# A product-key expert layer: 24 instead of 16 V rows as TensorE products inside the spreading, the last eight on TensorE too, the closing norms shared with GpSimd

### Which function is being tuned?

```python
def _peer(h, peer_wq, peer_subkeys, peer_u, peer_v):      # h: 512 tokens x 1024
    q = (t @ peer_wq).reshape(ntok, 8, 2, 128)
    s = jnp.einsum('thpd,hpnd->thpn', q, peer_subkeys)    # 128 keys per half
    s1, i1 = lax.top_k(s[:, :, 0], 16)
    s2, i2 = lax.top_k(s[:, :, 1], 16)
    cand = (s1[..., :, None] + s2[..., None, :]).reshape(ntok, 8, 256)
    top, pos = lax.top_k(cand, 16)                        # 16 experts of 16384 per head
    idx, gate = ..., jax.nn.softmax(top, axis=-1)
    def block(args):                                      # 128 tokens
        u = peer_u[ib]
        a = jax.nn.gelu(jnp.einsum('thkd,td->thk', u, tb), approximate=False)
        return jnp.einsum('thk,thkd->td', gb * a, peer_v[ib])
...
x1 = layernorm(alpha * x + (1 + gate1) * y_mix, ln1_g, ln1_b)   # after conv and gated attention
h2 = x1 * (1 + scale2) + shift2
out = layernorm(alpha * x1 + (1 + gate2) * _peer(h2, ...), ln2_g, ln2_b)
```

### What was edited?

Inside the spreading TensorE now takes the 24 V rows 120 to 143 (heads' groups 7 and 8, so sums in both pb and pa), with 48 half rows placed one by one over 62 groups of four tokens; their gathers beyond the first three are issued once row 155's gather of peer_u has been. The eight dots of rows 144 to 151 ahead of the spreading come without a V row. The reload of x1, gate2 and the norm parameters becomes seven transfers four blocks apart. The last eight V rows (248 to 255) are done by TensorE after the dense blocks, into pc, with diagonals that ScalarE makes; VectorE adds the sum. The closing norms go in the order of blocks 0, 2, 3, 1; GpSimd multiplies and adds the norm parameters for the first three.

```diff
@@ -35,6 +35,7 @@
 RS = 4
 LAG = 24
 DR = 6
+TAIL_T = 8
 LOWEST = -3.0e38
...
@@ -184,7 +185,8 @@
 
         x1r = big[:, 0:4096].rearrange("p (b d) -> p b d", b=NB)
         gate2r, ln2g, ln2b = (big[:, 4096 + D * i:4096 + D * (i + 1)] for i in range(3))
-        ln2t = [big[:, 7168:8192], big[:, 8192:9216]]
+        ln2t = [big[:, 7168 + D * i:7168 + D * (i + 1)] for i in range(NB)]
+        tail_diag = big[:, 7168 + NB * D:7168 + NB * D + TAIL_T * P].rearrange("p (s n) -> p s n", s=TAIL_T)
 
         sc_d = dram("scores_d", [HEADS, NB, P, 2 * NKEYS])
         x1_d = dram("x1_d", [NB, P, D])
...
@@ -324,6 +330,10 @@
 
         TAIL = TOPK * NF - LAG
 
+
+        LAST_T = TOPK * NF - TAIL_T
+        ln2_order = [0, 2, 3, 1]
+
         def v_slot(row):
             if row < TAIL:
                 return v_ring[:, row % RV, :], s_v[row % RV], row // RV + 1
...
@@ -337,9 +347,16 @@
         SPREAD_AT = TOPK * 9 + 8
 
 
-        BY_TENSOR = range(SPREAD_AT - LAG, SPREAD_AT - TOPK // 2)
-        row_half_at = {2 + 3 * k + half: (row, half) for k, row in enumerate(BY_TENSOR) for half in range(2)}
-        WITHIN = BY_TENSOR[0] // TOPK
+
+        BY_TENSOR = range(SPREAD_AT - LAG - 8, SPREAD_AT - TOPK // 2)
+        HALVES_IN = DT // 4 - 2
+        row_halves = {}
+        for k in range(2 * len(BY_TENSOR)):
+            row_halves.setdefault(1 + k * HALVES_IN // (2 * len(BY_TENSOR)), []).append((BY_TENSOR[k // 2], k % 2))
+        first_of = [min(r for r in BY_TENSOR if r // TOPK % 2 == b) for b in range(2)]
+        last_of = [max(r for r in BY_TENSOR if r // TOPK % 2 == b) for b in range(2)]
+
+        LATE = BY_TENSOR[-1] // TOPK
 
 
         WT = 256
...
@@ -496,15 +513,22 @@
                 else:
                     e = (i - NKEYS) * NKEYS
                     sp.dma_start(stream[i % RS], peer_v[e:e + NKEYS, :]).then_inc(s_s[i % RS], 16)
-                if i == NKEYS + 64:
-                    sp.dma_start(x1r[:, :, :], x1_d.rearrange("b p d -> p b d")).then_inc(s_tail, 16)
+                for b in range(NB):
+                    if i == NKEYS + 64 + 4 * b:
+                        sp.dma_start(x1r[:, b, :], x1_d[b]).then_inc(s_tail, 16)
+                if i == NKEYS + 80:
                     sp.dma_start(gate2r, gate2_d).then_inc(s_tail, 16)
+                if i == NKEYS + 84:
                     sp.dma_start(ln2g, ln2_g.partition_broadcast(P)).then_inc(s_tail, 16)
+                if i == NKEYS + 88:
                     sp.dma_start(ln2b, ln2_b.partition_broadcast(P)).then_inc(s_tail, 16)
-            for b in range(NB):
+            for p_, b in enumerate(ln2_order):
                 for half in range(2):
                     cols = slice(D // 2 * half, D // 2 * (half + 1))
-                    sp.wait_ge(s_fin, 2 * b + half + 1)
+                    if p_ < NB - 1:
+                        sp.wait_ge(s_finp, 2 * p_ + half + 1)
+                    else:
+                        sp.wait_ge(s_fin, half + 1)
                     sp.dma_start(out[0, b * P:(b + 1) * P, cols], x1r[:, b, cols]).then_inc(s_out, 16)
             sp.wait_ge(s_out, 16 * 2 * NB)
...
@@ -558,7 +582,10 @@
                     pool.wait_ge(s_vu, max(r for r in range(TAIL) if r % RV == k - RU) + 1)
                     pool.nop(nofuse=True)
                 elif k >= 0:
-                    pool.wait_ge(s_vu, row - RU - RV + 1)
+                    if row - RU - RV < LAST_T:
+                        pool.wait_ge(s_vu, row - RU - RV + 1)
+                    else:
+                        pool.wait_ge(s_vp, row - RU - RV - LAST_T + 1)
                     pool.nop(nofuse=True)
                 elif row >= RV:
                     pool.wait_ge(s_vu, row - RV + 1)
...
@@ -614,12 +641,19 @@
                 if n < NF:
                     gather_u(n, s)
                 if row == SPREAD_AT + RU - 1:
-                    for v_row in range(row - LAG, BY_TENSOR[-1] + 1):
+                    for v_row in BY_TENSOR[RV:]:
                         gather_v(*divmod(v_row, TOPK))
-                elif row >= LAG and not SPREAD_AT + RU <= row <= BY_TENSOR[-1] + LAG:
+                elif row >= LAG and row - LAG not in BY_TENSOR[RV:]:
                     gather_v(*divmod(row - LAG, TOPK))
                 if 3 <= n <= 5 and s % 4 == 1:
                     x1(*divmod(4 * (n - 3) + s // 4, 3))
+            for p_, b in enumerate(ln2_order[:-1]):
+                pool.wait_ge(s_nm, p_ + 1)
+                for half in range(2):
+                    cols = slice(D // 2 * half, D // 2 * (half + 1))
+                    times(ln2t[p_][:, cols], ln2t[p_][:, cols], ln2g[:, cols])
+                    pool.drain()
+                    plus(x1r[:, b, cols], ln2t[p_][:, cols], ln2b[:, cols]).then_inc(s_finp, 1)
 
 
         @block.scalar
...
@@ -847,10 +881,13 @@
                 hot = hot1[q % 2][:, i, :]
                 nc.scalar.activation(hot, hot, ACT.Identity, bias=0.0,
                                      scale=turned_[:, 2, t:t + 1]).then_inc(s_ga, 1)
-                if i == 3 and row_half_at.get(q + 1, (0, 1))[1] == 0:
-                    row = row_half_at[q + 1][0]
+                for row, half in row_halves.get(q + 1, []) if i == 3 else []:
+                    if half == 1:
+                        continue
+                    if row == TOPK * LATE:
+                        act.wait_ge(s_w8, 1)
                     if row == BY_TENSOR[0]:
-                        act.wait_ge(s_w8, 1)
+                        act.wait_ge(s_vu, row)
                     if row >= BY_TENSOR[0] + 2:
                         act.wait_ge(s_vu, row - 1)
                     n, s = divmod(row, TOPK)
...
@@ -858,12 +895,18 @@
                                          scale=expof[:, n % 4, s:s + 1]).then_inc(s_dg, 1)
             for n in range(SPREAD_AT // TOPK, NF):
                 bundle(n)
-            for b in range(NB):
-                act.wait_ge(s_lv, NB + b + 1)
-                nc.scalar.activation(stds[:, b % 2:b % 2 + 1], mvs[:, b % 2, 1:2], ACT.Sqrt).then_inc(s_ls, 1)
-                act.wait_ge(s_lr, b + 1)
-                nc.scalar.activation(ln2t[b % 2], ln2t[b % 2], ACT.Identity, bias=shifts[:, b % 2:b % 2 + 1],
-                                     scale=rstds[:, b % 2:b % 2 + 1]).then_inc(s_nm, 1)
+            act.wait_ge(s_wl, 1)
+            act.wait_ge(s_blk, NKEYS + 64)
+            for k in range(TAIL_T):
+                n, s = divmod(LAST_T + k, TOPK)
+                nc.scalar.activation(tail_diag[:, k, :], ident[:, :], ACT.Identity, bias=0.0,
+                                     scale=expof[:, n % 4, s:s + 1]).then_inc(s_dt, 1)
+            for p_ in range(NB):
+                act.wait_ge(s_lv, NB + p_ + 1)
+                nc.scalar.activation(stds[:, p_:p_ + 1], mvs[:, p_, 1:2], ACT.Sqrt).then_inc(s_ls, 1)
+                act.wait_ge(s_lr, p_ + 1)
+                nc.scalar.activation(ln2t[p_], ln2t[p_], ACT.Identity, bias=shifts[:, p_:p_ + 1],
+                                     scale=rstds[:, p_:p_ + 1]).then_inc(s_nm, 1)
 
 
         @block.vector
...
@@ -1170,7 +1213,7 @@
                         dot(n, s)
                     row = TOPK * n + s - LAG
                     if row >= 0 and row not in BY_TENSOR:
-                        if row % TOPK == 0:
+                        if row % TOPK == 0 and row // TOPK < NF - 1:
                             weights(row // TOPK)
                         weigh(row // TOPK, row % TOPK)
                     if s == TOPK // 2:
...
@@ -1198,11 +1241,13 @@
                         nc.vector.tensor_tensor(hot2[q % 2], iota[:, :].unsqueeze(1).to_broadcast(four),
                                                 turned_[:, 1, 4 * q:4 * q + 4].unsqueeze(2).to_broadcast(four),
                                                 ALU.is_equal).then_inc(s_ohv, 1)
-                    if q == 0:
-                        weights(WITHIN)
+                    if q == 2:
+                        weights(LATE)
                         nc.vector.nop(nofuse=True).then_inc(s_w8, 1)
-                    if q == DT // 4 - 6:
-                        add_rows(WITHIN % 2, BY_TENSOR[-1] + 1)
+                    if q == DT // 4 - 20:
+                        add_rows(1 - LATE % 2, TOPK * LATE)
+                    if q == DT // 4:
+                        add_rows(LATE % 2, BY_TENSOR[-1] + 1)
                     if q >= 2:
                         done = q - 2
                         dve.wait_ge(s_gt, 4 * done + 4)
...
@@ -1210,9 +1255,9 @@
                         nc.vector.tensor_tensor(part_, part_, bank[4 + done % 4].rearrange("p (t i) -> p i t", t=4),
                                                 ALU.mult).then_inc(s_wm, 1)
 
-            def normalise2(b, y):
-
-                ln_t, i = ln2t[b % 2], b % 2
+            def normalise2(p_, y):
+
+                b, ln_t = ln2_order[p_], ln2t[p_]
                 dve.drain()
                 nc.vector.tensor_tensor(ln_t, y, gate2r, ALU.mult)
```

(71 more changed lines are left out.)

### What did one profiled run look like?

One profiled execution on the slowest core, in us unless ns is written; L12 is line 12 of the kernel. 1 busy time (PEld: TensorE's weight loads), 2 busy tenths in 40 slices (PEclk: granted clock), 3 DMA queues, 4 the chain that ended last, 5 costly groups with the idle time before them and its releaser, 6 DMA issues.

```text
span 1525.6 us, 16229 instructions
## 1 busy us (share of the span) xinstructions
PE 1392.8 (91%) x5291; PEld 934.9 (61%) x5291; DVE 1175.4 (77%) x2275; ACT 272.4 (18%) x639; POOL 681.9 (45%) x578
## 2 busy tenths in 40 slices
PE   2999999989999999999999936878999996999992
PEld 2487867745568888888888835654444442444440
DVE  4653637587899999999999879997776766676678
ACT  1421111011111212121212115772000000000001
POOL 1006003236665555554545663203756564656650
PEclk8899999989999999999999977999999998999996
DMA  9956016479999999999999995305999999999992
GB/s 348 408 210 221 20 50 207 139 250 371 370 328 383 348 383 383 367 396 377 378 386 373 398 374 160 99 29 212 408 409 409 409 406 406 402 409 405 397 400 114
DMA packets 143081, 478.30 MB, mean 314 GB/s; under 512 B 15083, under 2 KB 35093, under 8 KB 138901
## 3 DMA queue, kind: packets, MB, share of 16 engines
q0 software_dynamic: 75648, 274.24, 47.5%
q1 hardware_dynamic: 63494, 198.85, 34.0%
q10 hardware_dynamic: 3856, 4.19, 0.8%
HBM read 468.83 MB, written 8.39 MB: 313 GB/s over the span
## 4 chain that ended last, share of the span: by engine, by line
DVE 41%; DMA 23%; PE 19%; issue 8%; DVEq 6%; POOL 4%; ACT 0%; POOLq 0%
DMA rings<-in_peer_v,idx 21%; DVE yf L1163 11%; PE pa L1359 8%; DVE rings L1139 6%; POOL rings L535 3%; DVEq L1094 3%; PE pb L1484 3%; DVE temps L1195 2%; DVE hT L1198 2%; DVE big L1210 2%; PE pb L1359 1%; DVE temps L1063 1%; DVE temps L1066 1%; DVE temps L1104 1%; DMA rings<-in_peer_u,idx 1%
## 5 line engine op out<-in xcount | busy, mean ns | idle before, releaser
L535 POOL DMA_INDIRECT rings<-in_peer_v,idx x256 | 303.3, 1185 | 408.8 <-DVE yf L1163 312.1
L535 POOL DMA_INDIRECT rings<-in_peer_u,idx x256 | 308.0, 1203 | 275.4 <-DVE temps L1139 112.9
L1139 DVE CUSTOM_DVE_ANT_0 rings<-rings,h2f 128x1024 f32<-128x1024 f32 x256 | 320.5, 1256 | 78.6 <-DMA rings<-in_peer_u,idx 77.8
L1163 DVE SCALAR_TENSOR_TENSOR yf<-rings,temps,yf 128x1024 f32<-128x1024 f32 x238 | 307.5, 1292 | 88.3 <-DMA rings<-in_peer_v,idx 84.8
L1676 PE MATMUL pa<-rings,big 128*128 128x512 f32 x256 | 122.3, 601 | 13.9 <-DMA rings<-in_peer_v 13.1
L1359 PE MATMUL pa<-hT,big 128*128 128x256 f32 (+2 forms) x528 | 131.7, 405 | 0.0
L1676 PE MATMUL pb<-rings,big 128*128 128x512 f32 x256 | 120.7, 594 | 0.0
L1676 PE MATMUL pa<-hT,big 128*128 128x512 f32 x256 | 120.3, 592 | 0.0
L1676 PE MATMUL pb<-hT,big 128*128 128x512 f32 x256 | 120.3, 593 | 0.0
L1359 PEld LDWEIGHTS pa<-hT,big 128*128 128x128 f32 (+1 forms) x528 | 98.0, 188 | 29.8 <-issue 17.3
L1631 PE MATMUL pa<-hT,rings 128*128 128x256 f32 x512 | 113.1, 379 | 0.0
(11 more groups left out here) (226 smaller groups left out, 1605.0 us busy)
## 6 DMA issues: line engine op xcount, KB each, us to landing
rings<-in_peer_ut SPq DMA_DIRECT2D x64, 512.0 KB, 6.8
hT<-in_peer_ut SPq DMA_DIRECT2D x64, 512.0 KB, 6.8
rings<-in_peer_v SPq DMA_DIRECT2D x64, 512.0 KB, 6.8
hT<-in_peer_v SPq DMA_DIRECT2D x64, 512.0 KB, 6.7
big<-in_w_mod SPq DMA_DIRECT2D x24, 1024.0 KB, 10.6
big<-in_w_in SPq DMA_DIRECT2D x16, 1024.0 KB, 6.8
big<-in_wq_tiles SPq DMA_DIRECT2D x8, 1024.0 KB, 8.2
big<-in_w_out SPq DMA_DIRECT2D x1, 4096.0 KB, 16.7
```

Source lines behind the costliest of these rows:

```text
L535: pool.indirect_dma_start(ring, None, table[:, :], bass.IndirectOffsetOnAxis(ap=idx_col, axis=0)).then_inc(landed, 16)
L1139: nc.vector.tensor_tensor_reduce(out=u, in0=u, in1=h2f[:, n % 2, :], scale=1.0, scalar=0.0, op0=ALU.mult, op1=ALU.add, accum_out=dots[:, n ...
L1163: nc.vector.scalar_tensor_tensor(out=y, in0=v, scalar=coef, in1=y, op0=ALU.mult, op1=ALU.add).then_inc(s_vu, 1)
```

### How fast was the old version?

| what | before |
| --- | --- |
| median of 3 runs | 1530.61 us (1528.69 to 1533.42) |
| the profiled execution, its own time | 1527.3 us |
| span of its profile | 1525.6 us |
| busy: TensorE, VectorE, GpSimd, ScalarE | 1392.8, 1175.4, 681.9, 272.4 us |
| chain that ended last, by engine | VectorE 41%, DMA 23%, TensorE 19%, issue 8%, GpSimd 4% |
| spreading on VectorE, by the chain | 923.5 to 1041.5 us |
| TensorE's longest wait, 880 to 925 us | 28.1 us, for VectorE's first one-hot matrix |
| end of the dense peer_v products | 1496.8 us |
| last V row on VectorE ended | 1496.5 us |

### What happened to the run time?

Faster: a run takes 0.62% less time than it did.

The changed kernel takes 1521.35 us (median of 8 runs, 1518.48 to 1524.79) against 1531.49 us (8 runs) before: ratio 0.9938, 95% interval 0.9926 to 0.995, about -10 us. The forecast was 1507 us with a range of 1499 to 1519: the direction held, the size did not. The profiled execution took 1521.52 us with a span of 1519.8 us; the span before was 1525.6, so the two traces differ by only 5.8 us. From that dot on it gained about 11.4 us. All medians here are of fast runs; of the ten runs with the reload in one burst one slow one, of 8546 us, is left out.

A forecast was written before the change was run, and what follows sets the result against it. VectorE was taken to bound the kernel up to the spreading's end, then TensorE's block stream, with DMA full until about 1488 us. -9.6 + 1.2 - 13 - 2.3 = -23.7 us gave 1507 us, range 1499 to 1519.

The forecast's parts named there:

- Ahead of the spreading, eight V rows off VectorE: Before the one-hot products build the weight block: eight V rows leave VectorE's chain, 1.20 us each, -9.6 us.
- a second sum: A second addition of a PSUM sum, for the V rows done by TensorE in the spreading, costs +1.2 us.
- VectorE goes on pacing the spreading: While one-hot products build the weight block, VectorE sets the pace, 1.84 us per group; 48 half rows fit below that.
- the rival in which ScalarE and TensorE pace it: In the spreading, 2.25 us per four tokens instead of 1.84, +26 us; reload still stalls, about 1546 us; slower given 0.02.
- TensorE's 13.1 us wait for a block goes: Last stage, peer_v stream: reload in seven pieces removes the wait, -13 us, TensorE's end about 1475 instead of 1496.8.
- its weakest term: After the spreading, DMA moves the same bytes; TensorE may take them from the gathers, so only half of 13 us comes.
- Eight V rows on TensorE right behind the dense products: After the dense blocks: 16 products of about 0.86 us, 14 us, while VectorE normalises two blocks at 5.1 us each.
- The closing: After the last products: addition 1.2, normalisation 5.1, scaling 1.2, finish 2.7, store 2.5 us; GpSimd finishes three blocks beside this.

### Why the direction was right and the size wrong

The main cause of the 10 us: work left VectorE's path at two places, and DMA, full in between, let only part of the rest through. The 24 V rows in the spreading alone brought 5.8 us (1525.13 against 1530.92). The eight last V rows on TensorE are worth 9.8 us with the reload in pieces (the kernel without them took 1531.17 us against 1521.35). The reload in pieces by itself costs 7 us (1537.92 against 1530.92), and within the change it is worth 6.4 (with the reload in one burst it took 1527.72 us).

The forecast was -23.7 us, and the traces show -11.4 from the dot of row 144 on. The 12.3 us between them, by the forecast's own terms: 1.4 ahead of and in the spreading, 6.4 where TensorE's wait was to go and the eight rows to follow at once (0.6 of it in the end of the dense products, 4.1 a wait for a gather, 1.7 slower products), and 4.5 in the closing. Positions below are distances from the dot of row 152, VectorE's first work after the spreading.

- **Ahead of the spreading, eight V rows off VectorE, forecast as -9.6 us, and a second sum as +1.2.** Right in mechanism, a little too large: the dots of rows 144 and 152 moved from 147.6 to 140.6 us apart, -7.0 instead of -8.4 (in the other five kernels with the 24 rows they lie 140.1 to 142.8 us apart). By parts it is -8.9 up to the start of the spreading, partly as the dot of row 146 now waits 1.2 us for its gather of peer_u, where a V row had stood between; and +1.9 from there to the dot of row 152, of which the second sum is 1.2.
- **VectorE goes on pacing the spreading.** Right: it took 920.3 to 1040.1 us, 119.8 us instead of 118.0, with the extra sum of 1.2 in it; the rival in which ScalarE and TensorE pace it, +26 us, did not come. (Its 2.25 us per four tokens was more than the 1.95 to which its five ScalarE operations of 0.39 us sum.)
- **TensorE's 13.1 us wait for a block goes, so 13 us come off the end.** This is the step that failed. The wait went, and TensorE's dense products ended 12.4 us earlier (442.9 instead of 455.3 us), but the end hangs on the gathers too, and up to 1480 us DMA was full: over 440 us it moved 398 GB/s before and 399 after, at a share of 1.01 both times. From 1250 to 1400 us the gathers moved 34.41 MB instead of 36.62, and SyncE's transfers 26.43 instead of 24.17. While TensorE had waited, the stream of blocks had stopped asking and the gathers had had its share. A block is 0.52 MB per 3.43 us, 153 GB/s; 13.1 us of wait are 3.8 blocks, 2.0 MB, and at the 256 GB/s that the gathers have beside a running stream (409 less 153) that is an estimate of about 8 us by which the gathers come later. Measured, the dot of row 255 came 10.3 us later. The prediction named this as its weakest term and allowed that half of the 13 us be lost, and about half was: with the eight products behind them the forecast had TensorE done at 456.1 us, and it was at 462.5. Where VectorE does all last V rows nothing of the 13 us comes, and the pieces make the kernel 7 us slower. Cutting the reload to an eighth, 3.2 MB less, an estimated 7.8 us at 409 GB/s, took 7.7 us off the changed kernel (about 8, give or take 3), though TensorE waited for no block in either. By the Trainium skill, DMA: Bandwidth & Descriptors, section Issuing engines are not separate DMA queues, transfers from all issuing engines run on the same 16 DMA engines and interleave; the trade between SyncE's stream and GpSimd's gathers agrees.
- **Eight V rows on TensorE right behind the dense products, 14 us.** The products take 13.75 us where their rows are there (seen with the reload cut, and with the reload in one burst). In the changed kernel they started 4.1 us late, for row 248's gather. Two things stand on the chain ahead of it: the gathers' delay above, and the norm of block 0, 5.0 us of VectorE between two V rows, for which GpSimd stood idle 5.06 us before it issued the last nine gathers, with DMA at a share of 0.64 from 1480 to 1484 us. The prediction did not price this norm's place, and its part in the 4.1 us was not tested. That the start hangs on the gather shows the run with GpSimd's closing operations cut short: its dense products ended 3 us earlier still (439.9), and the eight rows' products began no earlier (448.3 against 447.0). The first of the products ran at a granted clock of 0.50, 1.2 GHz, after TensorE had stood idle: 15.46 us. Together 5.8 us that the sum did not have. The Trainium skill, TensorE: Matmul & The Clock Gate, section What's actually happening, has an idle TensorE fall to 1.2 GHz and come back after sustained work; the trace agrees (0.96, 0.50, 0.73 in successive stretches, and 1.00 from 1491 us).
- **The closing: addition, norm, scaling, finish and store, 12.7 us at the durations of before, with GpSimd's share beside it for nothing.** It took 17.2 us. GpSimd's operations slowed four of VectorE's from 1.23, 1.23, 0.69 and 0.69 us to 2.33, 2.13, 1.61 and 1.59, 3.8 us in sum, and with GpSimd's cut to 16 of 512 columns they were back, the closing took 13.3 us and the kernel 1517.53, 3.8 less. The prediction priced GpSimd's time and left out what it does to VectorE's. By the Trainium skill, SBUF — State Buffer, section Who interferes with whom, a VectorE operation with two inputs in SBUF contends with a GpSimd one that reads SBUF; that agrees. ScalarE's scaling beside it took 1.25 us with GpSimd's full operations and with the cut ones.

The sum closes: -7.0 up to the dot of row 152; +7.2 to the end of TensorE's work (462.5 against 455.3); and 17.2 us instead of 28.8 from there to the end, -11.6. That is -11.4 us in the two traces, and -10.1 in the medians.

### What carries over to other kernels?

Where DMA's share is 1.0 over a whole stage, a wait of one reader is another reader's bandwidth: taking it away moves the end only if the one that gains is the one that ends last, so compare what each stream does after the wait, and count bytes as well as waits. Then look whether the share is still 1.0 when the last transfers are issued: here it was not, as work on VectorE had held their issue back. Moving a loader's burst and moving work between engines can be worth nothing or less one by one and pay together; here the pieces cost 7 us alone and were worth 6.4 beside the products that end on TensorE. Before closing work is given to GpSimd, look at which VectorE operations will stand beside it, and price them at the slow duration.

### What did the runs show of the hardware?

- A VectorE multiplication of 128x1024 with both inputs in SBUF took 1.23 us alone and 2.33 beside GpSimd's; the addition of the last rows' sum, with one input in PSUM, took 1.22 beside a multiplication of GpSimd's (from 1502.61 us, GpSimd's from 1502.48). GpSimd's own 128x512 operations were slowed too, from 1.26 to 2.24 and 2.06 us.
- A pause of TensorE of 4.1 us cost a further 1.7 us in the products behind it (15.46 against 13.75 us), and one of 8.4 us, in the run with GpSimd's operations cut short, cost 2.7 (16.48). At the start of the dense products a gap of 1.8 us was followed by a granted clock of 0.50 and by first blocks of 3.75 and 3.16 us in the changed kernel, and by full clock and 1.96 and 1.88 us in the run with the reload cut, with the same instructions: a short gap may or may not cost this. What decides it was not tested.
- In the changed kernel sixteen DMA engines held 404 to 409 GB/s, at a share of 1.02 or 1.03, over five stretches of 80 us from 1080 to 1480 us, with gathers of 4 KB rows and 512 KB block loads mixed.
